# Late query blocks in the projection, and a row-shared triangular solve in the delta rule

## The edit

In projg the query blocks of heads 0 and 1 stay where they were; those of heads 2 and 3 come last, behind all key and value blocks, and what was done for a normed block in the turn after it is added behind the loop for the last one.

In the delta rule the elimination of group 0 is divided by rows of the inverse: VectorE does rows 0 to 8, GpSimd rows 9 to 30 from column 9 on, before it turns to group 1; whoever reads the inverse waits for both. The preparation is reordered: smaller waits (for the rates, the cleared key buffers) replace the wait for all constants; TensorE waits for the state only where it is read; the state, the norm weight and the block mask are loaded later; the value and key loads of the sample and chunks 0 to 2, and the way of the sample's inverse through memory, are moved from behind the loop of the scores into it; the clearing of the inverse is moved behind the preparation of the rates.

```diff
@@ -400,7 +400,10 @@
 
 
 
-GDN_PLAN = [x for h in range(GH) for x in ((h, GDN_Q_WINDOW, P ** -0.5), (GH + h, CTX, 1.0), (2 * GH + h, CTX, None))]
+LATE = 2
+GDN_Q = [(h, GDN_Q_WINDOW, P ** -0.5) for h in range(GH)]
+GDN_PLAN = [x for h in range(GH) for x in (*GDN_Q[h:h + 1][:h < GH - LATE], (GH + h, CTX, 1.0), (2 * GH + h, CTX, None))]
+GDN_PLAN += GDN_Q[GH - LATE:]
 
 
 def project_gdn(nc, name, w_dram, par_dram, xh, xl, kv_dst, q_dst, tail_dram, tail_stored):
@@ -483,6 +486,7 @@
                     w.product(pe, acc[:, k % NB, 0:g.stop - g.start], n, xh, xl, g).then_inc(product, 1)
                 if n - 1 in normed_blocks:
                     sums(n - 1)
+            sums(N - 1)
 
         @block.scalar
         def _(act):
@@ -533,6 +537,8 @@
                     act.dma_start(to(n), y_n).then_inc(stored[b], 16)
                 if n - 1 in normed_blocks:
                     store_normed(n - 1)
+            roots(N - 1)
+            store_normed(N - 1)
             for b in range(2):
                 act.wait_ge(stored[b], 16 * ((N + 1 - b) // 2))
 
@@ -572,6 +578,7 @@
                 if n - 1 in normed_blocks:
                     scale(n - 1)
                 dve.drain()
+            scale(N - 1)
 
 
 def constants():
...
@@ -1339,11 +1350,10 @@
         @block.sync
         def _(sp):
             sp.dma_start(ba[:, 0:NCH], vb_dram[0:SEQ, SBW:].rearrange("(j p) c -> p j c", p=P)).then_inc(ba_in, 16)
-            for dst, src in ((rate, rate_dram), (out_w, out_w_dram), (same_block, same_block_dram)):
-                sp.dma_start(dst[:], src).then_inc(const_in, 16)
-            sp.wait_ge(const_set, 1)
+            sp.dma_start(rate[:], rate_dram).then_inc(rate_in, 16)
+            sp.wait_ge(ba_cleared, 1)
             sp.dma_start(ba[0:TS, NCH], vb_dram[SEQ:, SBW:]).then_inc(ba_in, 16)
-            sp.wait_ge(zeros_set, 1)
+            sp.wait_ge(key_cleared, 1)
 
             def tokens(j):
                 return (slice(SEQ, T), slice(0, TS)) if j == SAMPLE else (slice(j * P, (j + 1) * P), slice(0, P))
...
@@ -1404,23 +1414,28 @@
             for n in range(ALL + 3):
                 if n < ALL:
                     load_key(ORDER[n])
-                if n == 0:
+                if n == 2:
+                    for dst, src in ((out_w, out_w_dram), (same_block, same_block_dram)):
+                        sp.dma_start(dst[:], src).then_inc(const_in, 16)
                     sp.dma_start(state[:, 1], state_dram.rearrange("h k v -> k h v")).then_inc(state_in, 16)
+                if n == GROUP:
+                    sp.wait_ge(zeros_set, 1)
+                    load_kv(SAMPLE)
+                    for j in range(3):
+                        load_kv(j)
                 if n >= 3:
                     j = ORDER[n - 3]
                     store_blocks(j)
                     if j == SAMPLE:
-                        load_kv(SAMPLE)
                         sp.wait_ge(s_block_stored, 16)
                         sp.dma_start(s_blk[:].rearrange("h i c -> h (i c)"), s_block).then_inc(s_block_in, 16)
                     elif j % GROUP == GROUP - 1:
                         load_blocks(j // GROUP)
-            for j in range(3):
-                load_kv(j)
-            sp.wait_ge(s_solve_done, 1)
-            sp.dma_start(s_solved, s_x[:].rearrange("h c i -> h (c i)")).then_inc(s_solve_stored, 16)
-            sp.wait_ge(s_solve_stored, 16)
-            sp.dma_start(y_s[0:TS, :, 0:TS], s_solved.rearrange("h (c i) -> c h i", i=TS)).then_inc(y_s_in, 16)
+                    if j == GROUP + 1:
+                        sp.wait_ge(s_solve_done, 1)
+                        sp.dma_start(s_solved, s_x[:].rearrange("h c i -> h (c i)")).then_inc(s_solve_stored, 16)
+                        sp.wait_ge(s_solve_stored, 16)
+                        sp.dma_start(y_s[0:TS, :, 0:TS], s_solved.rearrange("h (c i) -> c h i", i=TS)).then_inc(y_s_in, 16)
             store_solved(0)
             for j in range(2):
                 load_y(j)
@@ -1445,8 +1460,10 @@
 
         @block.gpsimd
         def _(pool):
-            for s in (key[:, 4], kv[:, 4], q[:], gate[:]):
-                pool.memset(s, 0.0)
+            pool.memset(key[:, 4], 0.0)
+            pool.memset(q[:], 0.0)
+            pool.memset(gate[:], 0.0).then_inc(key_cleared, 1)
+            pool.memset(kv[:, 4], 0.0)
             for s in (y_s[:], y2[:], yt32[:], y[:]):
                 pool.memset(s, 0.0)
             for s in (yt64[:], r32[:]):
@@ -1470,7 +1487,19 @@
                     pool.drain()
                 del left[:n]
 
-            pool.wait_ge(const_set, 1)
+            pool.wait_ge(x_set, 1)
+            pool.wait_ge(block_in[0], 16)
+            for c in range(MINE, BLK - 1):
+                rest = BLK - 1 - c
+                t, inv, low = part_1[:, MINE:c + 1, 0:rest], x[:, 0], blk[:, 0]
+                pool.tensor_tensor(t, inv[:, MINE:c + 1, c:c + 1].to_broadcast([P, c + 1 - MINE, rest]),
+                                   low[:, c + 1:BLK, c].rearrange("p (a i) -> p a i", a=1)
+                                   .to_broadcast([P, c + 1 - MINE, rest]), ALU.mult)
+                pool.drain()
+                ins = pool.tensor_tensor(inv[:, MINE:c + 1, c + 1:BLK], inv[:, MINE:c + 1, c + 1:BLK], t, ALU.subtract)
+                if c == BLK - 2:
+                    ins.then_inc(solve_done, 1)
+                pool.drain()
             pool.wait_ge(block_in[1], 16)
             solve_on(11)
             for j in range(NCH - 3):
@@ -1482,9 +1511,7 @@
         @block.tensor
         def _(pe):
             ident = consts["ident"]
-            pe.wait_ge(const_in, 16 * 3)
             pe.wait_ge(rates_set, 1)
-            pe.wait_ge(state_in, 16)
             sums = lambda b: L[b][:].rearrange("p h c -> p (h c)")[:, 0:ALL * H]
             pe.matmul(sums(0), consts["upto"][:], g[:].rearrange("p j h -> p (j h)"), start=True, stop=True)
             pe.matmul(sums(1), ones[:], g[:].rearrange("p j h -> p (j h)"), start=True, stop=True).then_inc(gc_summed, 1)
...
@@ -1695,26 +1722,22 @@
         @block.vector
         def _(dve):
             tt = dve.tensor_tensor
+            dve.memset(ba[:, NCH], 0.0).then_inc(ba_cleared, 1)
             dve.memset(ones[:], 1.0)
             dve.memset(eps[:], EPS)
-            for s in (state[:, 0], ba[:, NCH], ss[:], x[:], s_x[:]):
-                dve.memset(s, 0.0)
-            dve.drain()
-            for n in range(NGROUP):
-                dve.memset(x[:, n].rearrange("p c i -> p (c i)")[:, 0::BLK + 1], 1.0)
-            dve.memset(s_x[:].rearrange("p c i -> p (c i)")[:, 0::TS + 1], 1.0)
+            dve.memset(ss[:], 0.0)
             dve.tensor_copy(ident_r[:], consts["ident"][:])
             dve.tensor_copy(from_here[:], four(consts["from_here"][:]))
-            dve.tensor_copy(later[:], four(consts["later"][:]))
-            dve.drain()
-            dve.sem_inc(const_set, 1)
-            dve.wait_ge(const_in, 16 * 3)
+            dve.wait_ge(rate_in, 16)
             dve.wait_ge(ba_in, 32)
             dve.tensor_copy(beta[:], ba[:, :, 0:H])
             dve.tensor_copy(log_beta[:], ba[:, :, 0:H])
             tt(g[:], ba[:, :, H:], rate[:, H:].rearrange("p (c h) -> p c h", c=1).to_broadcast([P, ALL, H]), ALU.add)
             dve.drain()
             dve.sem_inc(logits_set, 1)
+            dve.tensor_copy(later[:], four(consts["later"][:]))
+            dve.drain()
+            dve.sem_inc(const_set, 1)
 
             dve.wait_ge(logits_exp, 1)
             dve.tensor_scalar(beta[:], beta[:], 1.0, None, ALU.add)
@@ -1743,18 +1766,25 @@
             dve.sem_inc(gc_set, 1)
             dve.wait_ge(egc_set, 1)
             dve.scalar_tensor_tensor(k_scale[:], k_scale[:], -1.0, beta[:], ALU.mult, ALU.mult)
+            for s in (state[:, 0], x[:], s_x[:]):
+                dve.memset(s, 0.0)
             dve.drain()
+            for n in range(NGROUP):
+                dve.memset(x[:, n].rearrange("p c i -> p (c i)")[:, 0::BLK + 1], 1.0)
+            dve.memset(s_x[:].rearrange("p c i -> p (c i)")[:, 0::TS + 1], 1.0)
+            dve.drain()
+            dve.sem_inc(x_set, 1)
             pe = lambda s, j: dve.wait_ge(pe_step, at_pe[s, j])
             act = lambda s, j: dve.wait_ge(act_step, at_act[s, j])
 
-            def eliminate(inv, low, size, c):
-
-                left = size - 1 - c
-                t = part[0:inv.shape[0], 0:c + 1, 0:left]
-                tt(t, inv[:, 0:c + 1, c:c + 1].to_broadcast([inv.shape[0], c + 1, left]),
-                   low[:, c + 1:size, c].rearrange("p (a i) -> p a i", a=1).to_broadcast([inv.shape[0], c + 1, left]), ALU.mult)
+            def eliminate(inv, low, size, c, of):
+
+                left, n = size - 1 - c, min(c + 1, of)
+                t = part[0:inv.shape[0], 0:n, 0:left]
+                tt(t, inv[:, 0:n, c:c + 1].to_broadcast([inv.shape[0], n, left]),
```

(21 more changed lines are left out.)

## The computation

```python
qkv, new_buf = causal_conv(g_qkv, gdn_buf, conv_w)      # 4 taps over positions
qkv = jax.nn.silu(qkv)
gq, gk, gv = jnp.split(qkv, [GDN_QK_WIDTH, 2 * GDN_QK_WIDTH], axis=-1)
gq = l2norm(gq) * (GDN_DK ** -0.5)
gk = l2norm(gk)
...
m = jnp.where(strict, (k_beta @ k.T) * decay, 0.0)       # per chunk and head
t_inv = triangular_solve(m + eye, eye, lower, unit_diagonal)
u = t_inv @ (v * beta)
w = t_inv @ (k_beta * exp(g_cum))
# then, chunk after chunk:
v_new = u_c - w_c @ s
o_c = (q_c * exp(g_c)) @ s + qk_c @ v_new
s = s * exp(g_last) + (k_c * exp(g_last - g_c)).T @ v_new
```

## The kernel as it stood

| | us |
|---|---|
| median of 3 runs | 1264.36 |
| profiled execution | 1269.0 |
| its span (slowest core, core 2) | 1267.2 |
| TensorE busy | 1054.8 (83%) |
| VectorE busy | 642.6 (51%) |
| ScalarE busy | 567.5 (45%) |
| GpSimd busy | 343.0 (27%) |
| TensorE waiting for the state load in the delta rule | 18.9 |
| GpSimd waiting for the blocks of group 1 | 85.8 |
| mean granted TensorE clock, die 0 and die 1 | 0.918, 0.930 |

### One profiled run, no edit

How to read it: one execution, slowest core, us unless ns; L and a number is a source line. 1 busy time by engine, 2 the same in 40 slices (tenths; PEclk the granted TensorE clock), 3 DMA queues, 4 the chain that set the end, 5 groups by cost and what they waited for, 6 DMA issues and landing times. The chain is left out here.

```text
span 1267.2 us, 19613 instructions; the slowest of 8 cores (1243.8 to 1267.2 us)
## 1 busy us (share of the span) xinstructions
PE 1054.8 (83%) x7284; PEld 894.1 (71%) x7284; DVE 642.6 (51%) x1354; ACT 567.5 (45%) x1142; POOL 343.0 (27%) x366
## 2 busy tenths in 40 slices
PE   0899799986999999379999999387389995689996
PEld 0899799986988989244444444186278885689996
DVE  3886101131456554447877787426434542455663
ACT  3443100131455464448777777242235553344433
POOL 2452000002112210059888887400235000000000
PEclk9999899997999999769999999688679997798898
DMA  5343211352021210284646442045324421825441
GB/s 148 101 127 86 93 50 51 121 156 93 21 100 34 103 47 31 108 272 141 213 136 227 135 153 68 9 93 130 107 60 106 93 45 34 284 103 180 152 151 35
DMA packets 123128, 139.22 MB, mean 110 GB/s; under 512 B 38538, under 2 KB 98954, under 8 KB 121114
## 3 DMA queue, kind: packets, MB, share of 16 engines
q1 hardware_dynamic: 111082, 93.20, 25.7%
q0 software_dynamic: 9216, 33.56, 7.9%
q10 hardware_dynamic: 2736, 11.21, 2.3%
HBM read 112.95 MB, written 24.99 MB: 109 GB/s over the span
## 5 line engine op out<-in xcount | busy, mean ns | idle before, releaser
L275 PE MATMUL projg_acc<-xh,projg_w_hi 128*128 128x412 f32 (+2 forms) x352 | 123.8, 352 | 11.7 <-POOL projg_w_lo L309 11.7
L309 POOL TENSOR_TENSOR projg_w_lo<-projg_w_raw,projg_w_hi 128x1024 fp32r<-128x1024 f32 x12 | 37.9, 3159 | 325.7 <-ACT projg_w_hi L305 325.7
L276 PE MATMUL projg_acc<-xl,projg_w_hi 128*128 128x412 f32 (+2 forms) x352 | 122.0, 347 | 0.0
L277 PE MATMUL projg_acc<-xh,projg_w_lo 128*128 128x412 f32 (+2 forms) x352 | 122.0, 347 | 0.0
L275 PE MATMUL proj_acc<-xh,proj_w_hi 128*128 128x412 f32 (+2 forms) x256 | 85.4, 334 | 13.8 <-DVE proj_w_lo L309 13.8
L844 PE MATMUL attn_z<-attn_sp,consts 128*128 128x258 f32 (+2 forms) x256 | 90.9, 438 | 0.0
L277 PE MATMUL proj_acc<-xh,proj_w_lo 128*128 128x412 f32 (+2 forms) x256 | 85.0, 332 | 0.0
L276 PE MATMUL proj_acc<-xl,proj_w_hi 128*128 128x412 f32 (+2 forms) x256 | 85.0, 332 | 0.0
L275 PE MATMUL finish_acc<-finish_xn_hi,finish_w_hi 128*128 128x266 f32 x256 | 77.6, 303 | 4.8 <-DVE finish_xn_lo L2013 4.8
L817 POOL TENSOR_TENSOR attn_acc<-attn_acc,attn_sp 128x516 f32<-128x516 f32 (+1 forms) x60 | 77.0, 1283 | 12.5 <-DVE attn_sp L1169 8.7
L239 PE MATMUL rows_acc<-rows_hi,xh 128*128 128x260 f32 x272 | 79.6, 293 | 0.4 <-DVE rows_lo L252 0.4
(11 more groups left out here) (312 smaller groups left out, 2764.8 us busy)
## 6 DMA issues: line engine op xcount, KB each, us to landing
finish_w_raw<-in_w_finish SPq DMA_DIRECT2D x48, 512.0 KB, 3.6
tmp_gdn_kv<-projg_y ACTq DMA_DIRECT2D x8, 1028.0 KB, 5.4
proj_w_raw<-in_w_proj SPq DMA_DIRECT2D x16, 512.0 KB, 5.4
gdn_kv<-tmp_gdn_kv SPq DMA_DIRECT2D x16, 512.0 KB, 4.8
rows_x<-in_x SPq DMA_DIRECT2D x15, 512.0 KB, 4.6
projg_w_raw<-in_w_gdn SPq DMA_DIRECT2D x12, 512.0 KB, 3.4
out_vb<-rows_out SPq DMA_DIRECT2D x16, 260.0 KB, 4.8
out_k<-proj_out SPq DMA_DIRECT2D x4, 1028.0 KB, 4.8
```

The costliest lines, as they stand in the source:

```text
L275: pe.matmul(out, w_hi(c), x_hi(c), start=(c == 0), stop=False)
L276: pe.matmul(out, w_hi(c), x_lo(c), start=False, stop=False)
L277: mm = pe.matmul(out, w_lo(c), x_hi(c), start=False, stop=(c == KC - 1))
L309: eng.tensor_tensor(self.lo[:, n % self.splits], self.raw[:, n % self.raws], self.hi[:, n % self.splits].bitcast(F32), ALU.subtract).then_ ...
```

## On the chip

The edit hardly moved the run time (+0.35%).

The kernel after takes 1268.52 us (median of 20 runs), the one before 1264.78 us (median of 20). The ratio is 1.0035, with a 95% interval of 1.0019 to 1.005: slower by 4.4 us (0.0035 x 1264.8), a little, but clear of the noise. The medians are of all 20 executions, while the ratio leaves out those in which the cores of a die had a lower granted clock and ran longer, so it is the better measure. The forecast was 1261 us.

A forecast was written before the change was run, and what follows sets the result against it. Each stage counts by its own end: a serial tail after TensorE's last projection product, and waits around the delta rule's solve. Plus 11 and minus 14 gave -3, so 1261 us from 1264.4; 1250 to 1270 in 8 of 10 cases.

The forecast's parts named there:

- The tail of the projection: End of projg: two late queries run serially after the last key's store lands, so attention starts 11 us later.
- this chain: Late queries in projg: SiLU and square 1 us, then logarithm, exponential, SiLU, logarithm, exponential with table loads about 9.
- The delta rule: Delta-rule stage: earlier start, shared solve and earlier transfers together save 14 us; everything later keeps 7.4 us per chunk.
- The start: Delta rule: TensorE starts 7 us earlier without the state wait; 3 kept, since value loads hold the scores back.
- The shared solve: Delta rule: VectorE's 38 us solve keeps nine rows, about 2,000 elements go to GpSimd, 5 us less.
- The way of the solved rows: Delta rule, after the solve: 8 us of other transfers preceded the solved rows; now they go earlier, 6 us less.
- its way to the slower side: Delta rule: engines slow each other, scores lose their head start, only 4 of 14 us come, 1271 us; over 2% slower 0.03.

## Review

### Why the prediction had the mechanism and missed the side

The main cause. The kernel is 4.4 us slower (ratio 1.0035, 1.0019 to 1.005) because the two query blocks put last make the projection's tail 12.7 us longer, and the changes to the delta rule give back only about 9.5. Two kernels with one half of the change each were timed beside the kernel before, which took 1262.3 us there. The reordered projection alone, with the delta rule as before, ran 1274.9 us, by the ratio 12.1 over it; the delta rule's changes alone ran 1253.2 us, 9.0 under it. The forecast was 3 us faster, 1261 us in a range of 1250 to 1270: the measured 1268.5 lies in the range, but on the other side of no change.

The tail of the projection: forecast +11, measured +12.7 (mean of eight cores). The chain was named rightly. The last value block is indeed 6 us earlier. The first late query then waits for the store of the last key block, whose buffer it takes: VectorE waited 7.09 us. With buffers of their own for the late queries the stage was 5.1 us shorter and the kernel took 1262.6 us, level with the kernel before it was timed with (ratio 0.9996, 0.9974 to 1.0018), so this wait is 5 of the 12.7. The other 7.6 are what is left of two rounds of SiLU, square, sum, logarithm, exponential and scale, on blocks of 270 columns whose operations take 0.4 to 0.5 us behind table loads of 1.28: together 13.4 us from the first SiLU to the last store. With one late query the stage took 243.7 us (a single execution), between 234.7 with none and 247.4 with two. What the forecast had too short is this chain: from the first SiLU to the end of the second exponential it put 10 us, and the trace has 12.9 (528.44 to 541.38), as the second block's square and the two sums on TensorE, 1.1 and 1.4 us of waiting, had no place in it.

The Trainium skill, page "ScalarE: Activation LUTs", section "What ACT_TABLE_LOAD costs", has about 1283 ns for a load, and the trace agrees (1.28). It adds a drain of about 1380 ns at every switch; here it is not to be seen: a logarithm ended at 532.52, and the exponential behind the load began at 533.83, 1.31 us later.

The delta rule: forecast -14, measured -9.5. This is the step that failed, by the size of two of its three terms. They came out 4.5 us smaller together, and the tail 1.7 us longer; with that the sum turned from -3 to +3.

- The start. The forecast let the first product come 7 us earlier and kept 3 of that for the solve, since value loads now stand among the key loads. The 7 were right (first product 8.2 us into the stage instead of 15.0), but only 1.2 remained at the start of the solve (54.3 us into the stage instead of 55.5). TensorE waited 6.34 us for one key behind those loads; the kernel before had at most 3.68, and that after the solve had begun. With the three loads that are new there put behind the loop again the solve started 4.0 us earlier. Where the other 1.6 of the lost 5.6 us went no run shows.
- The shared solve. The forecast took 5 us off it, by VectorE's cost for the elements that it gives away, measured while GpSimd was idle. It came out 2.3 us shorter (35.2 instead of 37.5). While both engines solve, VectorE's operations are longer: 666 ns for 192 columns, 496 in a kernel where only the sharing was taken out. GpSimd's hardly are: 460 ns for 112 columns, 458 when it solves alone. The forecast named a mutual slowing and a lost head start, but only as its way to the slower side, at 1271 us, and gave the slowing no part in the sum.
- The way of the solved rows. Forecast -6, measured -6.1. The forecast said that other transfers stood on the queue before them; they left 7.5 us after the solve's end (mean of eight cores) and now leave at once. With three loads behind the loop again this stretch was 6.2 us longer, 2.9 by the later issue and 3.0 because the rows took 7.3 us to land instead of 4.3. The forecast had the first of these two costs. Its 6 us come from 7.4 us by which the rows leave sooner, less 1.5 by which their store lands later than before the change (4.2 us instead of 2.8).

On the second point the Trainium skill, page "GPSIMD Engine Reference", section "Key points", says that GpSimd shares its SBUF interfaces with VectorE, with contention for VectorE instructions that have two SBUF inputs; both of the solve's operations have two, and the runs agree with it. They show the slowing, not the interface.

What stays open. The means of the stretches add up to +1.6 us, and the timed difference is +4.4. Of that gap 2.2 us are the last stage, which the change does not touch, and there TensorE's granted clock differed: in the profile before, four cores had 0.86 to 0.88 and took 187.6 to 191.5 us, the other four 0.91 to 0.93 and 181.8 to 185.6 us; in the profile after all eight had 0.91 to 0.93 and took 181.9 to 187.0 us. For the rest, the time is that of the slowest core, and attention alone differs by 13 us between cores, so one profile can't give the sum to a microsecond. The two halves timed apart give +3.1, inside the interval of the whole (+2.4 to +6.3), which is enough for the cause.

### What to carry to other kernels

A small block is a good last block only if its chain is short: count the serial steps behind the last product, with a table load at each change of function, and not the elements. Look which buffer the last block inherits: a wait for the store of a large block that costs nothing while TensorE has other blocks to multiply (22.6 us in three waits before the change) counts at the end (5 of the 12.7 us). And where work goes to an engine that was idle, price it by the pace that both engines have together: the operations' durations in a trace in which one of them rests are the best case.

### What the runs showed of the hardware

- VectorE's elementwise products on two operands in SBUF took about a third longer while GpSimd did the same kind of work: 666 against 496 ns at 192 columns, 476 against 356 at 112. Not all did: at 135 columns the mean was 380 ns with the sharing and 384 without. GpSimd's own hardly changed: 460 against 458 ns at 112 columns.
- A table load stood even between the logarithm and the exponential in projg, 1.28 us each way. In the delta rule, where the kernel loads a set by hand at the start, exponentials and logarithms follow one another with no load between them.
- Three loads of 512 KB cost time at either place on the queue: 4.0 us in front of the solve, 6.2 us behind it. Between issue and landing, a store issued right behind them took 7.3 us instead of 4.3.
